# Two transformer blocks on one core: head norm, split and output GEMM of the last block in one stretch; the key and query norms of its projection one tile later

## The chip, the cores and the metric

The kernel runs on one core of a Trainium2 chip. TensorE (PE in the profile) multiplies, VectorE (DVE) and ScalarE (ACT) do elementwise work, SyncE (SP) and GpSimd (POOL) start transfers. The metric is the device time of one execution in microseconds (us); less is better.

## The reference

The reference runs a first block of two layers (mLSTM, window attention, plain attention, MLPs) and then a second block, also of two layers. The change touches only the second block:

```python
for l in range(DEPTH):                       # DEPTH = 2, 512 tokens, width 1024
    x = layer_norm(ALPHA * x + swiglu_half(x, ffn1_w1[l], ffn1_w3[l], ffn1_w2[l]), ln1_g[l], ln1_b[l])
    h = x @ w_in[l]
    (a_u, a_v, b_qkv, b_z, b_beta, b_decay, c_q, c_k, c_v, c_r, c_g) = jnp.split(h, split_at, axis=-1)
    out_a = spatial_gating(jax.nn.gelu(a_u), jax.nn.gelu(a_v), ...)     # 256 wide
    out_b = gated_deltanet(b_qkv, b_z, b_beta, b_decay, ...)            # 512 wide
    out_c = gla(c_q, c_k, c_v, c_r, c_g, ...)                           # 256 wide
    mix = jnp.concatenate([out_a, out_b, out_c], axis=-1) @ w_out[l]
    x = layer_norm(ALPHA * x + mix, ln2_g[l], ln2_b[l])
    x = layer_norm(ALPHA * x + swiglu_half(x, ffn2_w1[l], ffn2_w3[l], ffn2_w2[l]), ln3_g[l], ln3_b[l])
```

Inside `gated_deltanet` the projected q, k, v pass a causal convolution of 4 taps and a silu; q and k are then divided by their length over each head of 64 (`l2_norm`). The results of `gated_deltanet` and `gla` pass `rms_norm_2(o, g) * silu(gate)` over each head of 64; `out_a` has no such norm.

## The kernel before, in words

All activations lie transposed: 128 features on the partitions, tokens along the free axis, so a matrix of width 1024 is eight slices `[128, 512]` (`k` = 0 to 7). The concatenated mixer output is `Y` (a view of `H`, memory `XH`): slices 0 and 1 hold `out_a`, 2 to 5 `out_b`, 6 and 7 `out_c`.

**GEMMs.** Each fp32 product is made of three fast products of rounded operands: high times high, high times low, low times high. So the operand on the token side is *split* by VectorE (`split_input`, lines 336 and 674: a cast to the high part in `arena_r`, then a subtraction that gives the low part in `H_r`), and each weight slab of eight 128x128 tiles is split by ScalarE (`high_up_to`, line 365, `ring_hi`) and VectorE (`split_up_to`, line 374, `ring_r`). Weights arrive through a ring of four slabs; SyncE loads a slab into a slot once TensorE has used up what was there. A GEMM is a list of output tiles (`ftile`: 128 output features x 512 tokens). The first four tiles run *together* (for each `k` all four, 12 matmuls; 96 in all, 4 slabs), so that TensorE can begin with slice 0; each later tile alone takes 8 `k` x 3 = 24 matmuls and one slab. `gemm_pe` runs them in the order of the list; before step `k` it waits for the low part of the slice. `gemm_evac` is the side of ScalarE and VectorE: per tile, weight splits two slabs ahead, any extra work hung on the tile (`beside_act`, `beside_dve`), then the evacuation from PSUM. `beside_pe` runs on TensorE behind the tile's matmuls. `late` work (the silu of the convolution) runs on ScalarE two tiles later. Each engine executes its queue strictly in the order in which the program is written.

**PSUM.** `Banks.take` deals out banks from `banks.first` to 7 in turn; banks below are free for side products. A tile waits, at its first matmul, for the evacuation of the tile that had its bank before.

**Projection** (`in_plan`): tile 0 holds the gates' rows, tiles 1 to 12 the convolved keys (1 to 4), queries (5 to 8) and values (9 to 12), each copied twice by ScalarE (lines 1694 and 1697), convolved by VectorE (three instructions, line 1682) and put through a silu by ScalarE (line 1703); tiles 13 to 25 the rest. Hung beside them is the l2 norm of keys (part 0) and queries (part 1): `l2_squares_act` (ScalarE, line 1715), `l2_sums_pe` (TensorE sums over heads with a block matrix, fp32, line 1723), `l2_roots_act` (ScalarE, Ln then Exp, lines 1729 and 1732) and `l2_scale_dve` (VectorE, line 1739); then the rows of the decay gates (`gate_logs_act`, lines 1781 to 1785; `gate_sums_dve`, from line 1791; `gate_rows_act`, lines 1803 to 1805) and their transposition (`turn_rows_pe`, line 1812), and keys and values turned (`turn_keys_pe`, `turn_values_pe`).

**Around the output product** the stages are: `rec_*` (the recurrence, ending in four PSUM copies into `Y[:, 2..5]`, line 2341) and a barrier; `mix_norm` (built by `head_norm`: squares on ScalarE, line 986; six head sums on TensorE, line 1005; Ln and Exp on ScalarE, lines 992 and 996; two multiplications a slice on VectorE, lines 1013 and 1016) and a barrier; `add_split` (VectorE splits slices 0 to 7, and two slabs); then the `mix_plan` GEMM, whose sums for the layer norm run beside it. A barrier is an engine's drain, an increment of one semaphore and a wait for all three (line 318). The stages are listed by

```python
            add(rec_pe, rec_act, rec_dve)
            add(*mix_norm[l])
            add_split(H, True, LAT)
            add_gemm(mix_plan())
```

Of the kernel before, what the change touches and what calls it, by code (L numbers as in the profile page):

```python
# [15 lines left out]
ALU = mybir.AluOpType  # L16
# [3 lines left out]
P = 128  # L20
D = 1024
# [90 lines left out]
def ftiles(w, cols, kt=KD):  # L112

    return [(w, k, c, P) for c in range(cols[0], cols[1], P) for k in range(kt)]
# [25 lines left out]
def ttiles(w, cols, kt=KD):  # L140

    return [(w, k, c, P) for k in range(kt) for c in range(cols[0], cols[1], P)]
# [6 lines left out]

def stream():  # L150
# [13 lines left out]
    for l in range(2):  # L164
        for f in ("f", None, "g"):
            if f is None:
# [3 lines left out]
                s += ftiles(w, (3088, 3344)) + ftiles(w, (0, 512)) + ttiles(w, (2832, 3088)) + lead(f"out{l}", (0, D), 4)  # L170
# [53 lines left out]
def program(nc, xT_d, vec_d, shared_d, first_d, second_d, gup_d, sguw_d, sgub_d, crow_d, ada_d, w_d, out_d):  # L224
    with ExitStack() as ctx:
# [1516 lines left out]
        def in_plan(l):  # L1742
# [11 lines left out]
            t[7]["beside_pe"] = lambda pe: l2_sums_pe(pe, l, 0)  # L1754
            t[8]["beside_act"] = lambda act: (gate_logs_act(act, l, gates), l2_roots_act(act))
            t[9]["beside_dve"] = lambda dve: (l2_scale_dve(dve, 0), gate_sums_dve(dve, l))
            t[11]["beside_act"] = lambda act: l2_squares_act(act, l, 1)
            t[11]["beside_pe"] = lambda pe: l2_sums_pe(pe, l, 1)
            t[12]["beside_act"] = lambda act: (l2_roots_act(act), gate_rows_act(act))
            t[13]["beside_dve"] = lambda dve: l2_scale_dve(dve, 1)  # L1760
            t[13]["beside_pe"] = lambda pe: turn_rows_pe(pe, l)
            t[14]["beside_act"] = turned_rows_act
            t[15]["beside_pe"] = lambda pe: turn_keys_pe(pe, l)
            t[16]["beside_dve"] = lambda dve: key_rows_dve(dve, l)
            t[18]["beside_pe"] = lambda pe: turn_values_pe(pe, l)
            t[19]["beside_dve"] = value_rows_dve
# [95 lines left out]
        def mix_plan():  # L1862
# [5 lines left out]
            banks.first = 2  # L1868
            tiles = with_sums([ftile(x_x, LAT, "dve", ev_for(m)) for m in range(KD)], "mean")
            banks.first = 0  # L1870
            return together(tiles, 4)
# [447 lines left out]
        def rec_dve(dve):  # L2319
# [20 lines left out]
            for p in range(4):  # L2340
                nc.vector.tensor_copy(Y[:, 2 + p, :], PS[:, 4 + p, :])

        mix_norm = [head_norm([(Y[:, 2 + p, :], Y[:, 2 + p, :], "blk64", 1.0 / 64, "eps2", V("gdn_g", l), zp[:, p, :]) for p in range(4)]
                              + [(Y[:, 6 + p, :], Y[:, 6 + p, :], "blk64", 1.0 / 64, "eps2", V("gla_g", l), rg[:, p, :]) for p in range(2)], SC)
                    for l in range(2)]
# [72 lines left out]
        for l in range(2):  # L2418
# [6 lines left out]
            add(*mix_norm[l])  # L2425
            add_split(H, True, LAT)
# [120 lines left out]
```

## Time and profile before

| what | value |
|---|---|
| time, median of 3 runs | 4081.54 us (4079.99 to 4083.7) |
| the profiled execution: its time / its span | 4082.67 us / 4080.9 us |
| TensorE busy (matmul) | 3850.9 us, 94% of the span |
| VectorE busy | 2098.5 us, 51% |
| ScalarE busy | 1339.0 us, 33% |
| mean granted TensorE clock | 0.943 of full |

The span is what the profiler recorded of the program; the execution's own time is a little more. "Idle before" of an instruction is the time in which its engine stood still ahead of it, with what ended that.

### The profile page before, as it was taken

To read this page: it belongs to the slowest core of one execution; us is meant where nothing else is said; L and a number is where in the kernel's file an instruction comes from. 1 tells how busy PE (TensorE), PEld (TensorE's weight loads), DVE (VectorE), ACT (ScalarE), POOL (GpSimd) and SP (SyncE) were. 2 spreads that over 40 slices of the span, in tenths; PEclk is the share of its full clock that TensorE was granted. 3 is DMA by queue.
4 is the path that set the end of the run, shared out by engine and by line. 5 is a ranking of instruction groups with operands and counts; after the bars stand their busy time and mean duration, and the time that the engine had idled before them with its cause. 6 is when DMAs were issued, how large, how long until landed. Compare 5 with 4: busy or idle time off the path is not lost.

```text
span 4080.9 us, 44567 instructions
## 1 busy us (share of the span) xinstructions
PE 3850.9 (94%) x18548; PEld 3146.9 (77%) x18548; DVE 2098.5 (51%) x3648; ACT 1339.0 (33%) x2034; POOL 86.2 (2%) x164
## 2 busy tenths in 40 slices
PE   8998999999999999999999887999999989779998
PEld 5974489999975688888877565888788868467886
DVE  5936666644465533343365456433633473746335
ACT  5434532221365333222236203222322263123222
POOL 0100001111000000000000000000000000000000
PEclk9997999999999999999999758999999999579999
DMA  6410014433220222232222101222222222002222
GB/s 225 142 42 1 1 50 139 126 124 128 86 72 6 67 98 94 97 111 98 98 83 83 42 1 47 98 94 98 86 98 98 95 76 78 1 24 85 94 98 83
DMA packets 92876, 333.34 MB, mean 82 GB/s; under 512 B 11362, under 2 KB 11522, under 8 KB 92420
## 3 DMA queue, kind: packets, MB, share of 16 engines
q1 hardware_dynamic: 77040, 278.10, 20.3%
q0 software_dynamic: 12800, 41.95, 3.3%
q10 hardware_dynamic: 2836, 10.44, 0.7%
q8 instruction: 147, 2.41, 0.2%
q14 instruction: 53, 0.43, 0.0%
HBM read 328.35 MB, written 2.10 MB: 81 GB/s over the span
## 4 chain that ended last, share of the span: by engine, by line
PE 89%; DVE 6%; ACT 3%; issue 1%; DMA 0%; DVEq 0%; ACTq 0%; SPq 0%
PE PS L505 73%; PE PS L1072 2%; PE PS L507 2%; PE PS L1057 1%; PE PS L1088 1%; PE PS L1060 1%; PE PS L1418 1%; PE PS L2113 0%; PE PS L938 0%; PE PS L1389 0%; PE PS L710 0%; PE PS L1951 0%; PE PS L2116 0%; PE PS L2280 0%; ACT XH L885 0%
## 5 line engine op out<-in xcount | busy, mean ns | idle before, releaser
L505 PE MATMUL PS<-arena_r,ring_hi 128*128 128x512 f32 (+1 forms) x6224 | 2106.1, 377 | 97.3 <-DVE H_r L674 96.9
L505 PE MATMUL PS<-arena_r,ring_r 128*128 128x512 f32 (+1 forms) x4752 | 1782.6, 375 | 0.0
L505 PEld LDWEIGHTS PS<-arena_r,ring_hi 128*128 128x128 f32 x6224 | 1169.2, 189 | 279.3 <-DVE H_r L674 61.1
L505 PE MATMUL PS<-H_r,ring_hi 128*128 128x512 f32 (+1 forms) x3280 | 1232.5, 376 | 0.0
L505 PEld LDWEIGHTS PS<-arena_r,ring_r 128*128 128x128 f32 x4752 | 898.4, 189 | 131.9
L374 DVE TENSOR_TENSOR ring_r<-ring,ring_hi 128x1024 fp32r<-128x1024 f32 x514 | 627.6, 1221 | 670.1 <-ACT ring_hi L365 669.7
L365 ACT ACTIVATE ring_hi<-ring 128x1024 fp32r<-128x1024 f32 x514 | 542.0, 1056 | 908.8 <-DMA ring<-weights_dram 888.9
L505 PEld LDWEIGHTS PS<-H_r,ring_hi 128*128 128x128 f32 x3280 | 623.8, 190 | 95.0 <-issue 2.2
L1648 ACT ACTIVATE arena<-PS 128x512 f32<-128x512 f32 x88 | 52.6, 598 | 531.9 <-PE PS L505 531.9
L1226 DVE SCALAR_TENSOR_TENSOR XH<-PS,mods,XH 128x256 f32<-128x256 f32 (+1 forms) x144 | 68.5, 524 | 237.0 <-PE PS L505 237.0
L1652 DVE SCALAR_TENSOR_TENSOR arena<-arena,PS 128x512 f32<-128x512 f32 x88 | 60.4, 686 | 226.4 <-PE PS L505 226.4
L336 DVE CAST arena_r<-arena 128x512 fp32r<-128x512 f32 (+1 forms) x184 | 74.2, 403 | 198.4 <-ACT arena L1272 195.3
L1271 ACT ACTIVATE arena<-PS 128x384 f32<-128x384 f32 (+1 forms) x96 | 49.9, 520 | 281.1 <-PE PS L505 281.1
L1243 DVE TENSOR_TENSOR arena_r<-arena,arena_r 128x512 fp32r<-128x512 f32 (+1 forms) x184 | 118.9, 646 | 6.4
L1659 DVE SCALAR_TENSOR_TENSOR XH<-XH,PS 128x512 f32<-128x512 f32 x64 | 43.9, 686 | 151.8 <-PE PS L505 151.8
L1072 PE MATMUL PS<-arena 128*128 128x512 f32 (+1 forms) x184 | 98.0, 639 | 3.2 <-ACT arena L1148 3.2
L674 DVE TENSOR_TENSOR H_r<-XH,arena_r 128x512 fp32r<-128x512 f32 (+1 forms) x144 | 91.1, 633 | 4.9
L1088 PEld LDWEIGHTS PS<-con,arena 128*128 128x128 f32 x368 | 43.0, 148 | 64.2 <-issue 47.0
L1103 DVE TENSOR_REDUCE small<-PS 128x1 f32<-128x768 f32 (+3 forms) x80 | 61.7, 771 | 54.5 <-PE PS L1060 40.1
L1682 DVE SCALAR_TENSOR_TENSOR arena<-arena,vec 128x511 f32<-128x511 f32 (+2 forms) x72 | 53.5, 748 | 52.3 <-ACT arena L1697 50.6
L1137 ACT ACTIVATE arena<-PS,small 128x768 f32<-128x768 f32 (+3 forms) x80 | 59.2, 740 | 40.0 <-DVE small L1108 40.0
L336 DVE CAST arena_r<-XH 128x512 fp32r<-128x512 f32 (+1 forms) x144 | 56.3, 391 | 19.7 <-ACTq L318 17.7
(359 smaller groups left out, 3173.9 us busy)
## 6 DMA issues: line engine op xcount, KB each, us to landing
ring<-weights_dram SPq DMA_DIRECT2D x526, 512.0 KB, 3.3
rstd<-ada_later_dram POOLq DMA_DIRECT2D x54, 256.0 KB, 2.9
mean<-ada_later_dram POOLq DMA_DIRECT2D x53, 256.0 KB, 3.0
ada_extra<-ada_later_dram POOLq DMA_DIRECT2D x53, 256.0 KB, 3.0
XH<-xT_dram ACTq DMA_DIRECT2D x1, 3072.0 KB, 20.3
ring<-weights_dram ACTq DMA_DIRECT2D x4, 512.0 KB, 4.3
out_dram<-XH SPq DMA_DIRECT2D x8, 256.0 KB, 2.0
con<-second_dram ACTq DMA_DIRECT2D x1, 1536.0 KB
```

What stands on the lines that cost most here:

```text
L336: return nc.vector.tensor_copy(out, src)
L365: nc.scalar.activation(ring_hi[:, n % RING, :, :], ring[:, n % RING, :, :], ACT.Copy).then_inc(hi_ready.sem, 1)
L374: nc.vector.tensor_tensor(ring_lo[:, slot, :, :], ring[:, slot, :, :], ring_hi[:, slot, :, :].bitcast(F32), ALU.subtract).then_inc(lo_read ...
L505: ins = pe.matmul(PS[:, o.bank, 0:hi - lo], w[:, 0, :], x, **flags)
L507: ins = pe.matmul(PS[:, o.bank, 0:t["n"] * P], x, w.rearrange("p a b -> p (a b)"), **flags)
L674: nc.vector.tensor_tensor(H_r[:, k, lo:hi], x, x_hi.bitcast(F32), ALU.subtract).then_inc(xlo_ready.sem, 1)
L1072: ins = pe.matmul(PS[0:g["m"], 6 + gi % 2, :], g["v"](kts[t]), turned[gi % 2][:, t, :], start=(t == 0), stop=(t == len(kts) - 1))
L1088: ins = pe.transpose(turned_ps, p_tile, C("ident"))
L1103: v_link(dve, nc.vector.tensor_reduce(col(i, 0), s_all(i, g), AX, ALU.max))
L1226: ins = nc.vector.scalar_tensor_tensor(out=X[:, m, a:b], in0=ps[:, a - lo:b - lo], scalar=mods[:, l, s, gate + m:gate + m + 1], in1=X[:, m ...
L1243: nc.vector.tensor_tensor(h_lo(lo, hi), h(lo, hi), h_hi(lo, hi).bitcast(F32), ALU.subtract).then_inc(hidden_ready.sem, 1)
L1652: return nc.vector.scalar_tensor_tensor(out=h[:, m, :], in0=h[:, m, :], scalar=0.5, in1=ps, op0=ALU.mult, op1=ALU.mult)
```

## The change

Four edits, all in the second block.

1. *Weight stream and order.* A list `MIX_ORDER` gives the order in which the output GEMM takes its eight slices; the weight tiles are streamed in that order.
2. *One stretch.* `mix_norm` with its barrier and `add_split` are replaced by one stage without a barrier: `mix_first_sums_pe`, `mix_act`, `mix_dve`. VectorE splits slices 0 and 1, then norms, gates and splits the other six one after the other. TensorE makes the first four head sums, then enters the GEMM; the last two are made inside it, ahead of its step 2 (`beside_pe_at`).
3. *PSUM.* The GEMM's tiles use banks 4 to 7 in place of 2 to 7.
4. *Projection.* Sums, roots, scaling and all turned rows, keys and values are hung one tile later; squares and the gates' own work stay.

```diff
+MIX_ORDER = [0, 1, 6, 7, 2, 3, 4, 5]
...
-                s += ftiles(w, (3088, 3344)) + ftiles(w, (0, 512)) + ttiles(w, (2832, 3088)) + lead(f"out{l}", (0, D), 4)
+                s += ftiles(w, (3088, 3344)) + ftiles(w, (0, 512)) + ttiles(w, (2832, 3088))
+                s += [(f"out{l}", k, c, P) for k in MIX_ORDER for c in range(0, 4 * P, P)]
+                s += [(f"out{l}", k, c, P) for c in range(4 * P, D, P) for k in MIX_ORDER]
...
-            t[7]["beside_pe"] = lambda pe: l2_sums_pe(pe, l, 0)
-            t[8]["beside_act"] = lambda act: (gate_logs_act(act, l, gates), l2_roots_act(act))
-            t[9]["beside_dve"] = lambda dve: (l2_scale_dve(dve, 0), gate_sums_dve(dve, l))
+            t[8]["beside_pe"] = lambda pe: l2_sums_pe(pe, l, 0)
+            t[8]["beside_act"] = lambda act: gate_logs_act(act, l, gates)
+            t[9]["beside_act"] = lambda act: l2_roots_act(act)
+            t[9]["beside_dve"] = lambda dve: gate_sums_dve(dve, l)
+            t[10]["beside_dve"] = lambda dve: l2_scale_dve(dve, 0)
             t[11]["beside_act"] = lambda act: l2_squares_act(act, l, 1)
-            t[11]["beside_pe"] = lambda pe: l2_sums_pe(pe, l, 1)
-            t[12]["beside_act"] = lambda act: (l2_roots_act(act), gate_rows_act(act))
-            t[13]["beside_dve"] = lambda dve: l2_scale_dve(dve, 1)
-            t[13]["beside_pe"] = lambda pe: turn_rows_pe(pe, l)
-            t[14]["beside_act"] = turned_rows_act
-            t[15]["beside_pe"] = lambda pe: turn_keys_pe(pe, l)
+            t[12]["beside_pe"] = lambda pe: l2_sums_pe(pe, l, 1)
+            t[12]["beside_act"] = lambda act: gate_rows_act(act)
+            t[13]["beside_act"] = lambda act: l2_roots_act(act)
+            t[14]["beside_dve"] = lambda dve: l2_scale_dve(dve, 1)
+            t[14]["beside_pe"] = lambda pe: turn_rows_pe(pe, l)
+            t[15]["beside_act"] = turned_rows_act
+            t[16]["beside_pe"] = lambda pe: turn_keys_pe(pe, l)
...
-            banks.first = 2
-            tiles = with_sums([ftile(x_x, LAT, "dve", ev_for(m)) for m in range(KD)], "mean")
+            banks.first = 4
+            tiles = with_sums([ftile(lambda k, lo, hi: x_x(MIX_ORDER[k], lo, hi), LAT, "dve", ev_for(m)) for m in range(KD)], "mean")
             banks.first = 0
+            tiles[0]["beside_pe_at"] = {2: mix_last_sums_pe}
...
+        def mix_first_sums_pe(pe):
+
+            for i in range(4):
+                pe.wait_ge(mx_sq.sem, mx_sq.next("pe"))
+                pe.matmul(PS[:, i, :], C("blk64"), sq_mix[i], start=True, stop=True).then_inc(mx_sum.sem, 1)
+
+        def mix_last_sums_pe(pe):
+
+            for i in range(4, 6):
+                pe.wait_ge(mx_sq.sem, mx_sq.next("pe"))
+                pe.wait_ge(mx_std.sem, mx_std.at("pe", i - 4))
+                pe.matmul(PS[:, i - 4, :], C("blk64"), sq_mix[i], start=True, stop=True).then_inc(mx_sum.sem, 1)
+            mx_std.advance("pe", 6)
+
+        def mix_act(act):
+
+            for i in range(6):
+                nc.scalar.activation(sq_mix[i], Y[:, MIX_ORDER[2 + i], :], ACT.Square).then_inc(mx_sq.sem, 1)
+            high_up_to(act, Splits.high + 1)
+            for group in (range(4), range(4, 6)):
+                for i in group:
+                    act.wait_ge(mx_sum.sem, mx_sum.next("act"))
+                    ins = nc.scalar.activation(sq_mix[i], PS[:, i % 4, :], ACT.Ln, bias=V("eps2"), scale=1.0 / 64)
+                a_link(act, ins)
+                for i in group:
+                    nc.scalar.activation(sq_mix[i], sq_mix[i], ACT.Exp, scale=-0.5).then_inc(mx_std.sem, 1)
+            high_up_to(act, Splits.high + 1)
+
+        def mix_dve(dve, l):
+
+            (lo, hi), = LAT
+            for k in MIX_ORDER[:2]:
+                split_input(dve, H, True, k, lo, hi)
+            for i, k in enumerate(MIX_ORDER[2:]):
+                y, gain, gate = Y[:, k, :], V("gla_g" if k >= 6 else "gdn_g", l), rg[:, k - 6, :] if k >= 6 else zp[:, k - 2, :]
+                dve.wait_ge(mx_std.sem, mx_std.next("dve"))
+                v_link(dve, nc.vector.scalar_tensor_tensor(out=y, in0=y, scalar=gain, in1=sq_mix[i], op0=ALU.mult, op1=ALU.mult))
+                v_link(dve, nc.vector.tensor_tensor(y, y, gate, ALU.mult))
+                split_input(dve, H, True, k, lo, hi)
+                if i in (1, 4):
+                    split_up_to(dve, Splits.at + 1)
...
-            add(*mix_norm[l])
-            add_split(H, True, LAT)
+            add(mix_first_sums_pe, mix_act, lambda e, l=l: mix_dve(e, l), barrier=False)
+            split_tiles_of(LAT)
             add_gemm(mix_plan())
```

**TensorE's queue at the output GEMM.** Before, behind the recurrence's last product (line 2301), all six head sums stand ahead of the GEMM's first step:

```order
L2293 MATMUL PS<-arena,XH 128x64 x8
L2301 MATMUL PS<-arena 64x128 x4
L2301 MATMUL PS<-XH,arena 64x128 x4
L1005 MATMUL PS<-arena,con 128x512 x6
L505 MATMUL PS<-arena_r_51,ring_hi 128x512
L505 MATMUL PS<-H_r_49,ring_hi 128x512
```

After it, line 505 has become 510, and the sums are lines 2359 and 2366; between these two rows stand the 24 matmuls of the GEMM's steps 0 and 1:

```order
L2310 MATMUL PS<-XH,arena 64x128 x4
L2359 MATMUL PS<-arena,con 128x512 x4
L510 MATMUL PS<-arena_r_51,ring_hi 128x512
...
L510 MATMUL PS<-arena_r_51,ring_r_50 128x512
L2366 MATMUL PS<-arena,con 128x512 x2
L510 MATMUL PS<-arena_r_51,ring_hi 128x512
```

Two of the six sums have moved behind the first quarter of the four tiles' work.

**VectorE's queue there.** Before, six pairs of multiplications, then the splits, a weight slab (line 374) behind every third slice:

```order
L1013 SCALAR_TENSOR_TENSOR XH<-XH,vec,arena 128x512
L1016 TENSOR_TENSOR XH<-XH,arena 128x512
...
L336 CAST arena_r_51<-XH 128x512
L674 TENSOR_TENSOR H_r_49<-XH,arena_r_51 128x512
...
L374 TENSOR_TENSOR ring_r_50<-ring,ring_hi 128x1024
```

After it (336, 374, 674 have become 341, 379, 679; the multiplications are lines 2391 and 2392) the queue opens with the splits of slices 0 and 1, and each later slice has its four instructions in a row:

```order
L341 CAST arena_r_51<-XH 128x512
L679 TENSOR_TENSOR H_r_49<-XH,arena_r_51 128x512
L2391 SCALAR_TENSOR_TENSOR XH<-XH,vec,arena 128x512
L2392 TENSOR_TENSOR XH<-XH,arena 128x512
L341 CAST arena_r_51<-XH 128x512
L679 TENSOR_TENSOR H_r_49<-XH,arena_r_51 128x512
L379 TENSOR_TENSOR ring_r_50<-ring,ring_hi 128x1024
```

What TensorE waits for at step `k` is now the `k`-th such group, and no longer the end of all six pairs.

**ScalarE's queue in the projection**, from the end of the gates' logs (tile 8) on. Before, the roots of part 0 follow at once:

```order
L1785 ACTIVATE rstd<-rstd,vec 8x512
L1729 ACTIVATE arena<-PS,vec 128x512 x4
L1732 ACT_TABLE_LOAD
L1732 ACTIVATE arena<-arena 128x512 x4
L1694 ACTIVATE arena<-PS 128x512
L1697 ACTIVATE arena<-PS,vec 128x512
L1703 ACT_TABLE_LOAD
L1703 ACTIVATE arena<-arena 128x512
L365 ACTIVATE ring_hi<-ring 128x1024
```

After it (1694, 1697, 1703, 1729, 1732, 365 have become 1699, 1702, 1708, 1734, 1737, 370), tile 8's evacuation and tile 9's silu and slab come first, and the Ln of the roots needs its table loaded again:

```order
L1793 ACTIVATE rstd<-rstd,vec 8x512
L1699 ACTIVATE arena<-PS 128x512
L1702 ACTIVATE arena<-PS,vec 128x512
L1708 ACT_TABLE_LOAD
L1708 ACTIVATE arena<-arena 128x512
L370 ACTIVATE ring_hi<-ring 128x1024
L1734 ACT_TABLE_LOAD
L1734 ACTIVATE arena<-PS,vec 128x512 x4
L1737 ACT_TABLE_LOAD
L1737 ACTIVATE arena<-arena 128x512 x4
```

In the whole program ScalarE loads a table 95 times in place of 83: four more in each layer's projection, two more in each layer's mix.

## Rows read from the trace of the kernel before

**Rows 1.** The page: busy time, share and instructions of each engine.

```profile
PE 3850.9 (94%) x18548; PEld 3146.9 (77%) x18548; DVE 2098.5 (51%) x3648; ACT 1339.0 (33%) x2034; POOL 86.2 (2%) x164
```

**Rows 2.** Timeline, output product, first layer: start, duration, engine, instruction, [idle before].

```profile
2459.87 8.19 PE L1005 MATMUL PS<-arena,con 128*128 128x512 f32 x12 [3.37 <-ACT arena L986]
...
2481.03 0.76 PE L505 MATMUL PS<-arena_r,ring_hi 128*128 128x512 f32 x1 [12.97 <-DVE H_r L674]
...
2510.65 0.59 PE L387 MATMUL PS<-scratch,con 128*128 128x512 f32 x1
```

**Rows 3.** Windows around the GEMM's start: us, PE, PEld, DVE, ACT, POOL, clock, DMA.

```profile
2481.00:2486.00 5.00, 4.97 (x12) 3.94 (x13) 4.86 (x9) 0.72 (x1) 0.00 (x0) 0.50 0.00 0
2486.00:2506.00 20.00, 20.00 (x90) 16.56 (x89) 9.52 (x14) 3.19 (x3) 0.00 (x0) 1.00 0.24 79
```

**Rows 4.** Timeline of TensorE in the projection, first layer.

```profile
2165.92 3.59 PE L1723 MATMUL PS<-arena,con 128*128 128x512 f32 x8
...
2195.72 5.37 PE L1723 MATMUL PS<-arena,con 128*128 128x512 f32 x8 [4.43 <-ACT arena L1715]
...
2211.84 0.60 PE L1812 MATMUL PS<-con,arena 128*128 128x128 f32 x4
```

**Rows 5.** The chain that ended last, same place: start, duration, what.

```profile
2201.09 10.91 PE PS L505 x48
```

**Rows 6.** Timeline of ScalarE between the recurrence and the GEMM.

```profile
2459.10 2.19 ACT L986 ACTIVATE arena<-XH 128x512 f32<-128x512 f32 x4 [3.74 <-DVEq L318]
...
2463.66 0.63 ACT L986 ACTIVATE arena<-XH 128x512 f32<-128x512 f32 x1 [1.08 <-PE PS L1005]
...
2465.60 3.58 ACT L992 ACTIVATE arena<-PS,vec 128x512 f32<-128x512 f32 x6
...
2470.49 3.23 ACT L996 ACTIVATE arena<-arena 128x512 f32<-128x512 f32 x6
...
2479.72 2.01 ACT L365 ACTIVATE ring_hi<-ring 128x1024 fp32r<-128x1024 f32 x2 [6.00 <-DVEq L318]
```

**Rows 7.** Timeline of VectorE at the same place.

```profile
2471.22 0.75 DVE L1013 SCALAR_TENSOR_TENSOR XH<-XH,vec,arena 128x512 f32<-128x512 f32 x1 [12.19 <-ACT arena L996]
2472.01 0.69 DVE L1016 TENSOR_TENSOR XH<-XH,arena 128x512 f32<-128x512 f32 x1
...
2479.77 0.43 DVE L336 CAST arena_r<-XH 128x512 fp32r<-128x512 f32 x1
...
2480.84 0.42 DVE L336 CAST arena_r<-XH 128x512 fp32r<-128x512 f32 x1
...
2482.97 1.22 DVE L374 TENSOR_TENSOR ring_r<-ring,ring_hi 128x1024 fp32r<-128x1024 f32 x1
```

**Rows 8.** Timeline, the same place in the second layer.

```profile
3618.76 2.19 ACT L986 ACTIVATE arena<-XH 128x512 f32<-128x512 f32 x4 [3.74 <-DVEq L318]
...
3670.63 1.02 PE L387 MATMUL PS<-scratch,con 128*128 128x512 f32 x2
```

**Rows 9.** Timeline of ScalarE in the projection, first layer.

```profile
2174.00 2.37 ACT L1729 ACTIVATE arena<-PS,vec 128x512 f32<-128x512 f32 x4
...
2179.78 0.57 ACT L1694 ACTIVATE arena<-PS 128x512 f32<-128x512 f32 x1
...
2180.95 1.28 ACT L1703 ACT_TABLE_LOAD   x1
...
2183.73 0.58 ACT L1694 ACTIVATE arena<-PS 128x512 f32<-128x512 f32 x1
...
2206.93 0.63 ACT L1803 ACTIVATE arena<-mean 8x512 f32<-8x512 f32 x1
```

**Rows 10.** Timeline of VectorE in the projection, first layer.

```profile
2185.00 2.49 DVE L1739 SCALAR_TENSOR_TENSOR arena<-arena 128x512 f32<-128x512 f32 x4
2187.55 0.48 DVE L1791 MEMSET arena<- 128x512 f32 x1
...
2191.15 2.30 DVE L1682 SCALAR_TENSOR_TENSOR arena<-arena,vec 128x511 f32<-128x511 f32 x3
```

More of the change, by code:

```diff
@@ L1753, in in_plan @@
             t[7]["beside_act"] = lambda act: l2_squares_act(act, l, 0)
-            t[7]["beside_pe"] = lambda pe: l2_sums_pe(pe, l, 0)
-            t[8]["beside_act"] = lambda act: (gate_logs_act(act, l, gates), l2_roots_act(act))
-            t[9]["beside_dve"] = lambda dve: (l2_scale_dve(dve, 0), gate_sums_dve(dve, l))
-            t[11]["beside_act"] = lambda act: l2_squares_act(act, l, 1)
-            t[11]["beside_pe"] = lambda pe: l2_sums_pe(pe, l, 1)
-            t[12]["beside_act"] = lambda act: (l2_roots_act(act), gate_rows_act(act))
-            t[13]["beside_dve"] = lambda dve: l2_scale_dve(dve, 1)
-            t[13]["beside_pe"] = lambda pe: turn_rows_pe(pe, l)
-            t[14]["beside_act"] = turned_rows_act
-            t[15]["beside_pe"] = lambda pe: turn_keys_pe(pe, l)
-            t[16]["beside_dve"] = lambda dve: key_rows_dve(dve, l)
-            t[18]["beside_pe"] = lambda pe: turn_values_pe(pe, l)
-            t[19]["beside_dve"] = value_rows_dve
+            t[8]["beside_pe"] = lambda pe: l2_sums_pe(pe, l, 0)
[3 more added lines that the diff above has]
+            t[10]["beside_dve"] = lambda dve: l2_scale_dve(dve, 0)
+            t[11]["beside_act"] = lambda act: l2_squares_act(act, l, 1)
+            t[12]["beside_pe"] = lambda pe: l2_sums_pe(pe, l, 1)
[5 more added lines that the diff above has]
+            t[16]["beside_pe"] = lambda pe: turn_keys_pe(pe, l)
+            t[17]["beside_dve"] = lambda dve: key_rows_dve(dve, l)
+            t[19]["beside_pe"] = lambda pe: turn_values_pe(pe, l)
+            t[20]["beside_dve"] = value_rows_dve
             return together(t, 4)
@@ L2341, in rec_dve @@
                 nc.vector.tensor_copy(Y[:, 2 + p, :], PS[:, 4 + p, :])
-        mix_norm = [head_norm([(Y[:, 2 + p, :], Y[:, 2 + p, :], "blk64", 1.0 / 64, "eps2", V("gdn_g", l), zp[:, p, :]) for p in range(4)]
-                              + [(Y[:, 6 + p, :], Y[:, 6 + p, :], "blk64", 1.0 / 64, "eps2", V("gla_g", l), rg[:, p, :]) for p in range(2)], SC)
-                    for l in range(2)]
+        mx_sq, mx_sum, mx_std = (signal(n) for n in ("mix_squares_ready", "mix_sums_ready", "mix_roots_ready"))
@@ new lines, in program @@
+        sq_mix = [area(SC + 512 * i, 512) for i in range(6)]
+        def mix_first_sums_pe(pe):
[8 more added lines that the diff above has]
+            mx_std.advance("pe", 6)
```

## The prediction

> **What bounds the kernel now.** The page first: TensorE is busy for 94% of the span, the others for about half or less [rows 1]. So time comes back only where TensorE stands still or runs at half clock. The timeline of TensorE around the two edited places shows where that is. At the output product of the first layer it begins the head sums at 2459.87, ends them 8.19 us later, and then stands for 12.97 us until the low part of the first slice is there; the GEMM starts at 2481.03 [rows 2]. It starts at half clock: 0.50 up to 2486, 1.00 behind it, with 12 matmuls in the first 5 us against 90 in the next 20 [rows 3]. In the projection it waits 4.43 us for the squares of part 1 (the queries), and the four sums behind that take 5.37 us where those of part 0 took 3.59 [rows 4]: the clock again. A matmul at full clock takes 10.91/48 = 0.227 us [rows 5], a single tile 24 of them = 5.45 us, the four tiles together 96 = 21.8 us. The end of that unit before is the start of the sum behind tile 4 less one tile: 2510.65 - 5.45 = 2505.2 [rows 2], 46.1 us after the first square at 2459.10 [rows 6]. In the second layer it is 3670.63 - 5.45 - 3618.76 = 46.4 us [rows 8]. Behind the unit nothing is edited but the banks, so this length is what the change can shorten.
>
> **The output product, step by step** (first layer, absolute times). *ScalarE*: four squares take 2.19 us, a single one 0.63, so each costs 0.52 when they follow each other [rows 6]. Six in a row end at 2462.3, one weight slab (2.01 for two [rows 6]) at 2463.3, a table load of 1.28 [rows 9] at 2464.6. The four Ln (six take 3.58, so 0.58 each [rows 6]) would end at 2467.0. *TensorE*: the six sums before ended at 2459.87 + 8.19 = 2468.06 [rows 2]; the last ones run at full clock at 3.59/4 = 0.9 each [rows 4], so the fourth ended at about 2466.3, if the clock rises when it did; at half clock all through (the square that waited for sum 1 began at 2463.66 [rows 6], 3.8 us after the first sum, or 1.7 to 1.9 a sum) it is 2467.1. With the first, the fourth Ln ends at 2467.2, the Exp table is there at 2468.5, and VectorE begins 0.73 us after the first Exp, as before (2470.49 to 2471.22 [rows 6, 7]): at 2469.25.
>
> *VectorE* splits slices 0 and 1 from 2459.2 on, long before. A normed slice is a chain: first multiplication 0.79 (2471.22 to 2472.01), the second 0.69 and some 0.05 for its wait, cast and subtraction 1.07 (2479.77 to 2480.84) [rows 7]: 2.60 us a slice, with the low part visible 0.1 later. A weight slab adds 1.22 less 0.08 of overlap. Low parts of the six are then ready at 2471.95, 2474.55, (slab) 2478.3, 2480.9, 2483.5, (slab, ready 2484.6) 2487.3.
>
> *TensorE*: GEMM steps 0 and 1 from 2466.2 on, 5.45, to 2471.65; the last two sums, about 1.8, to 2473.4 (their roots' banks are free since 2469.7); then steps of 12 x 0.227 = 2.72 us. Step 2 starts at 2473.5 (slice ready 2471.95), 3 at 2476.3, 4 at 2479.0 (2478.3), 5 at 2481.7 (2480.9), 6 at 2484.6 (the slab decides), 7 at 2487.4 (2487.3). End 2490.1, or 31.0 us after the first square. The two engines run neck and neck: 2.60 + a share of two slabs against 2.72. The second pair of roots costs ScalarE two more loads and is due at 2480.8 for slice 4; from the sums' end at 2473.4 it needs 1.28 + 1.2 + 1.3 + 1.1 = 4.9, so 2.5 us are to spare. The full clock from the start of the GEMM is no extra term: it is inside the 31.0. In the second layer the same chain, counted from its first square, gives the same 31.0, since VectorE's chain, which starts from the ScalarE queue, sets it. The term is 46.1 - 31.0 = **15.1** and 46.4 - 31.0 = **15.4 us**, together 30.5.
>
> *Four banks*: tile 4 needs the bank of tile 0. VectorE is through with slice 7 at 2487.2, then has two slabs to split (2.4) and evacuates tile 0 by 2490.3; TensorE asks at 2490.1. I take nothing; if VectorE is late here it costs that lateness, in full.
>
> **The projection, first layer.** What moves off TensorE's path: 4.43 us of wait and 5.37 - 3.59 = 1.8 of half clock [rows 4]. What takes its place is ScalarE, whose queue now holds two more table loads for each of the two parts. Its chain: gate logs end at 2174.00. Tile 8's two copies and the load behind them begin 1.17 apart, table, silu and slab take 2183.73 - 2180.95 = 2.78: 2177.95. Roots took 2179.78 - 2174.00 = 5.78 [rows 9], plus a table 1.30: 2185.0. Tile 9's copies, table, silu, slab 3.95: 2189.0. Now VectorE: tile 9's convolution is over, the slab 2190.2, the scaling 2187.55 - 2185.00 = 2.55 [rows 10]: 2192.7, and ScalarE's squares of part 1, at the head of its queue since 2191.5, wait for it (they share a buffer). Squares to 2194.9, copies 1.07, silu and slab 1.5: 2197.5. Gate rows, three at 0.65 [rows 9] and two tables: 2202.0. Copies, table, silu, slab: 2205.95. Roots 7.1: **2213.1**.
>
> TensorE: from 2165.92 tile 8, sums (3.45), tiles 9 to 12, sums, tiles 13 and 14: 5.45 x 7 + 3.45 x 2 puts the end of tile 14 at 2211.0; the squares of part 1 are long there. But `turn_rows_pe` overwrites a sum's bank and waits for the last root: a new wait of 2.1 us, behind which the GEMM's tiles are queued. Before, that turning began at 2211.84 [rows 4] with one tile fewer done. So it comes 1.3 later with 5.45 more behind it: a gain of **4.15 us** a layer, 8.3 in two. Without the new wait it would be 6.2 a layer. Bounds for a gap of this size: nothing beyond itself, or the 1.8 of half clock that followed the gap of 4.43. I take nothing, since it is half as long. Slabs: tile 12's is split by 2190.2 and needed at 2191.2; tile 11 to 16's others have more. The gates' sums (2191.15 - 2187.55 = 3.6 [rows 10]) now stand before and not behind the scaling and end before tile 9's copies.
>
> The table loads are where a page speaks against this change. In the trace a load, a silu and a weight slab together take 2.78 us [rows 9], which leaves no room beside the load's 1.28. The Trainium skill (ScalarE: Activation LUTs, What ACT_TABLE_LOAD costs) puts every switch at about 2.66 us, 1283 ns of load plus a drain of about 1380 ns. By that rule ScalarE would be late with everything here; by the row it is not, and the sum goes by the row.
>
> **Sum.** 30.5 + 8.3 = 38.8 us. Against the profiled execution, 4082.67, that is 4043.9; it lay 1.1 above the median of the runs, so **4043 us**.
>
> **Rivals.**
> - *Forecast*: 33 to 43 us gained, 4038 to 4048. It takes in both bounds of the gap (3.6 less), the turning's wait gone (4.2 more), the fourth sum late, and a VectorE chain 0.3 a slice longer or shorter. 0.66.
> - *The projection's wait only moves*: if ScalarE or VectorE are 4 us later than I have them (the chain has over thirty instructions without slack, and one late slab of tile 12 stops TensorE), the turning takes all that the sums gave. For it: before, ScalarE was already the one waited for. Against: each duration is a row of this stretch. 30.5 gained: 4051. 0.14.
> - *VectorE cannot feed the unit*: a wait of more than 0.1 a slice goes straight into the unit's end, twice over where the evacuation of tile 0 is late too. 3 to 5 us a layer lost: 4050. 0.13.
> - *Half clock all through the unit (the other side)*: if the small waits keep the clock from rising, the four sums end at 2467.1, and 96 matmuls at 5/12 = 0.42 us (12 in 5 us [rows 3]) and two sums at 1.7 take 43.7: end 2510.9, 5.7 later than before in each layer. With the projection's 8.3 the kernel is 3 us slower, 4084. It decides from about 100 matmuls a layer at half clock. Against: the clock rose within the six sums before, and those stood in worse gaps. 0.02 in full; 0.03 for one layer or part of it, 4050 to 4065.
> - *A switch of tables costs a drain too*: a stretch of nine loads, 1.4 more each, would turn the rows 12 us later in each layer, and put VectorE's start in the unit 2.8 later: 38.8 - 24 - 5.6 = 9 gained, 4073. The rule behind it is the page named above. 0.02.
>
> **Numbers.** Time 4043. The first three cases and the bounds give 4036 to 4054, which leaves less than 2 in 10 outside. A measurement of this kernel tells 0.2% (8 us) from nothing: faster 0.96, same 0.03, slower 0.01.
>
> **What would show it.** In the changed trace: the sum behind tile 4 of the output product comes 31.0 + 5.45 = 36.5 us after the first square in both layers; no wait of TensorE over 1 us between them; clock 1.00 from the GEMM's first step; the wait at the sums of part 1 gone; a wait of about 2 us at the turning of the rows. It would be wrong if slices come slower than 2.7 us each, if the clock falls in the unit, or if the projection has a wait for a weight slab or a longer one at the turning.

## The result, and the profile after

| what | before | after |
|---|---|---|
| time, median | 4081.47 us (4079.99 to 4083.7, 4 runs) | 4044.84 us (4036.41 to 4045.94, 4 runs) |
| the profiled execution: its time / its span | 4082.67 / 4080.9 us | 4045.87 / 4044.1 us |
| mean granted TensorE clock | 0.943 | 0.946 |

The ratio is 0.9909, with an interval from 0.9896 to 0.9921: the kernel is faster by 36.6 us. The forecast was 4043 us, with a range of 4036 to 4054. The first line of the page after the change, as [rows 1]:

```profile
PE 3848.6 (95%) x18548; PEld 3142.1 (78%) x18548; DVE 2100.2 (52%) x3648; ACT 1354.6 (33%) x2046; POOL 86.1 (2%) x164
```

TensorE and VectorE did the same instructions. ScalarE did 12 more, the table loads, and was busy 1354.6 - 1339.0 = 15.6 us longer, 1.30 for each.

**The output product, first layer.** The timeline of TensorE, against [rows 2]:

```profile
2455.59 6.67 PE L2359 MATMUL PS<-arena,con 128*128 128x512 f32 x8 [3.37 <-ACT arena L2372]
...
2467.56 1.88 PE L2366 MATMUL PS<-arena,con 128*128 128x512 f32 x4
...
2491.37 1.02 PE L392 MATMUL PS<-scratch,con 128*128 128x512 f32 x2
```

Between the first sums and the last row no line of TensorE carries a bracket of idle time: the wait of 12.97 us is gone. The windows from the GEMM's first matmul on, against [rows 3] (us, PE, PEld, DVE, ACT, POOL, clock, DMA):

```profile
2461.60:2466.60 5.00, 5.00 (x22) 3.93 (x21) 1.57 (x3) 4.80 (x8) 0.00 (x0) 1.00 0.00 0
2466.60:2490.60 24.00, 24.00 (x102) 18.83 (x102) 23.31 (x34) 10.09 (x11) 0.00 (x0) 1.00 0.25 88
```

The clock is full at once, and neither engine has idle time to speak of: TensorE is busy for 24.00 and VectorE for 23.31 of 24.00 us. ScalarE at the same place, against [rows 6]:

```profile
2454.81 3.23 ACT L2372 ACTIVATE arena<-XH 128x512 f32<-128x512 f32 x6 [3.74 <-DVEq L323]
...
2463.00 1.28 ACT L2380 ACT_TABLE_LOAD   x1
2464.30 2.19 ACT L2380 ACTIVATE arena<-arena 128x512 f32<-128x512 f32 x4
```

The first square is at 2454.81, so the sum behind tile 4 (line 392) comes 2491.37 - 2454.81 = 36.56 us after it, where it took 51.55 before. VectorE, against [rows 7]:

```profile
2464.96 0.75 DVE L2391 SCALAR_TENSOR_TENSOR XH<-XH,vec,arena 128x512 f32<-128x512 f32 x1 [7.88 <-ACT arena L2380]
2465.75 0.69 DVE L2392 TENSOR_TENSOR XH<-XH,arena 128x512 f32<-128x512 f32 x1
2466.47 0.43 DVE L341 CAST arena_r<-XH 128x512 fp32r<-128x512 f32 x1
2466.93 0.69 DVE L679 TENSOR_TENSOR H_r<-XH,arena_r 128x512 fp32r<-128x512 f32 x1
2467.54 0.74 DVE L2391 SCALAR_TENSOR_TENSOR XH<-XH,vec,arena 128x512 f32<-128x512 f32 x1
```

It begins 10.15 us after the first square, and a slice takes 2467.54 - 2464.96 = 2.58. The second layer, against [rows 8]:

```profile
3598.55 3.23 ACT L2372 ACTIVATE arena<-XH 128x512 f32<-128x512 f32 x6 [3.74 <-DVEq L323]
...
3634.97 1.02 PE L392 MATMUL PS<-scratch,con 128*128 128x512 f32 x2
```

That is 36.42 us, from 51.87.

**The projection, first layer.** TensorE's timeline, against [rows 4]:

```profile
2170.91 3.59 PE L1728 MATMUL PS<-arena,con 128*128 128x512 f32 x8
...
2196.13 3.60 PE L1728 MATMUL PS<-arena,con 128*128 128x512 f32 x8
...
2212.99 0.66 PE L1820 MATMUL PS<-con,arena 128*128 128x128 f32 x4 [2.36 <-ACT arena L1737]
```

The sums of part 1 wait for nothing and run at full clock; the turning of the rows (line 1820) waits 2.36 us for the last root. ScalarE behind tile 12, ahead of that turning:

```profile
2205.72 1.28 ACT L1734 ACT_TABLE_LOAD   x1
2207.01 2.42 ACT L1734 ACTIVATE arena<-PS,vec 128x512 f32<-128x512 f32 x4
2209.45 1.28 ACT L1737 ACT_TABLE_LOAD   x1
2210.75 2.19 ACT L1737 ACTIVATE arena<-arena 128x512 f32<-128x512 f32 x4
```

From a load's start to the next activation is 1.29 or 1.30 us.

**Where the 36.8 us between the two profiled spans lie.** Three lengths are used from here on. **A** is from the first sum of part 0 to the turning of the rows. **B** is from there to the first square of the output product: the other projection tiles and the recurrence, which no edit changes. **C** is from that square to the sum behind tile 4. A tile of 5.45 us is added to or taken from A and B (and the stretch ahead of A) where a kernel has its sums or its turning one tile earlier or later, so that the same work is compared: A always holds tiles 9 to 14 or as many, B what the changed kernel has there.

| stretch | before | after | gained |
|---|---|---|---|
| start to A | 2165.92 | 2165.46 | 0.46 |
| layer 1: A | 45.92 | 42.08 | 3.84 |
| layer 1: B | 241.81 | 241.82 | -0.01 |
| layer 1: C | 51.55 | 36.56 | 14.99 |
| behind C to A of layer 2 | 819.53 | 818.11 | 1.42 |
| layer 2: A | 45.84 | 42.08 | 3.76 |
| layer 2: B | 237.29 | 241.54 | -4.25 |
| layer 2: C | 51.87 | 36.42 | 15.45 |
| behind C to the end | 410.27 | 409.13 | 1.14 |
| sum | 4080.9 | 4044.1 | 36.80 |

The edited stretches gained 38.04. B of layer 2, where nothing was edited, gave back 4.25, and the other unedited stretches together are 3.01 shorter. The experiments went there too.

### The profile page after: what moved, and what is told of

Read it like the earlier page. It is cut to its first block, busy times and chain, and to the rows that moved or that the text cites. A ratio compares the mean times of both kernels' runs of the same rounds, so it can differ in the third digit from the quotient of the medians.

```text
span 4044.1 us, 44571 instructions
## 1 busy us (share of the span) xinstructions
PE 3848.6 (95%) x18548; PEld 3142.1 (78%) x18548; DVE 2100.2 (52%) x3648; ACT 1354.6 (33%) x2046; POOL 86.1 (2%) x164
## 4 chain that ended last, share of the span: by engine, by line
PE 90%; DVE 4%; ACT 4%; issue 1%; DMA 0%; DVEq 0%; ACTq 0%; SPq 0%
PE PS L510 73%; PE PS L1077 2%; PE PS L512 2%; PE PS L1062 1%; PE PS L1093 1%; PE PS L1065 1%; PE PS L1423 1%; PE PS L2122 1%; PE PS L1942 0%; PE PS L1943 0%; PE PS L943 0%; PE PS L1394 0%; PE PS L715 0%; PE PS L1960 0%; PE PS L2125 0%
```

## The experiments

All ran beside the kernel before, in four jobs; two kernels whose "before in its job" is the same number ran in the same job. The lengths are those of each profiled execution.

| kernel | time us (runs) | before in its job | ratio [95%] | A, layers 1 / 2 | B | C |
|---|---|---|---|---|---|---|
| e1_projection_only | 4079.42 (12) | 4079.31 | 0.9997 [0.9983, 1.0011] | 42.08 / 42.08 | 241.80 / 241.91 | 51.77 / 51.59 |
| e11_projection_again | 4080.16 (11) | 4080.04 | 1.0003 [0.9992, 1.0014] | 42.10 / 42.10 | 242.11 / 241.89 | 51.59 / 51.59 |
| e9_before_again | 4079.05 (11) | 4080.04 | 0.9992 [0.9982, 1.0002] | 45.94 / 47.33 | 237.47 / 239.00 | 51.84 / 51.69 |
| e2_mix_only | 4047.17 (6) | 4079.31 | 0.9931 [0.9908, 0.9954] | 45.95 / 45.67 | 241.94 / 241.14 | 36.29 / 36.47 |
| e8_after_again | 4045.95 (6) | 4079.31 | 0.9922 [0.9899, 0.9945] | 42.07 / 42.09 | 241.94 / 241.90 | 36.46 / 36.30 |
| e4_roots_stay | 4053.44 (6) | 4079.31 | 0.9939 [0.9918, 0.996] | 40.79 / 40.80 | 245.85 / 246.04 | 36.53 / 36.50 |
| e5_gate_left_out | 4046.52 (4) | 4080.29 | 0.9918 [0.9902, 0.9933] | 42.08 / 42.08 | 241.71 / 241.65 | 36.36 / 36.10 |
| e6_gate_twice | 4052.0 (4) | 4080.29 | 0.9932 [0.9917, 0.9947] | 42.08 / 42.08 | 241.83 / 237.23 | 40.90 / 40.63 |
| e7_plain_order | 4046.24 (4) | 4080.29 | 0.9917 [0.99, 0.9933] | 42.07 / 42.08 | 241.96 / 241.78 | 36.47 / 36.35 |
| e3_turns_later | 4039.35 (4) | 4080.29 | 0.99 [0.9885, 0.9915] | 39.55 / 39.55 | 240.53 / 240.08 | 36.28 / 36.27 |
| e10_turns_later_again | 4040.69 (4) | 4080.04 | 0.99 [0.9887, 0.9914] | 39.56 / 39.56 | 239.51 / 239.94 | 36.27 / 36.33 |
| e12_projection_turns_later | 4067.22 (12) | 4080.59 | 0.9972 [0.9962, 0.9981] | 39.55 / 39.55 | 240.35 / 239.81 | 51.93 / 51.73 |

**The two parts, each alone.** `e1_projection_only` is the kernel before with edit 4, `e2_mix_only` the changed kernel without it:

```diff
# e1: the kernel before, and of the diff only the block
+            t[8]["beside_pe"] = lambda pe: l2_sums_pe(pe, l, 0)
...
+            t[16]["beside_pe"] = lambda pe: turn_keys_pe(pe, l)
# e2: the changed kernel, with this block as it was
```

> The projection's edit alone; the output product as before. Theory (the sums of part 1 no longer wait, a new wait at the turning of the rows takes a third of it back): from the first of part 0's sums to the turning 47.5 us with one tile more inside, so 3.8 us gained in each layer, 7.6 in all: 4074. Rival (the sums' wait is paid again further on in the projection, or the gain needs the other edit): within 2 us of before, 4080 to 4082.

> The output product's edit alone; the projection as before. Theory: from the first square to the sum behind tile 4 of the output product 36.5 us in both layers in place of 51.6 and 51.9, so 30.4 gained: 4051. Rival (part of the 36.6 us by which the spans differ comes from elsewhere, from the clock of the unchanged stages): the two lengths are the same as in the changed kernel but the time is off by more than 3 us from 4051, and this kernel and the one with the projection alone do not add up to the changed one.

Each part shortens its own stretch by what it does in the whole: A is 42.08 in e1 and in the changed kernel, C is 36.3 to 36.5 in e2. For the time, the output product alone gives 32.1 us and is 1.2 us behind the changed kernel of the same job (e8). That is 3.8 us less than the 4051 expected, with the lengths as expected, so its rival is borne out: part of the difference comes from stretches that no edit touches. (Its lengths are those of an execution of 4055.0 us, the second longest of its six.) The projection alone gives nothing (0.9997), the time of its rival. So the gain of A, 3.8 us a layer, did not reach the end. I ran it again later, beside a second profile of the kernel before.

**The changed kernel again**, to see what repeats:

> The changed kernel itself once more, for its spread and for the clock of the stretches that the change does not touch. Theory (in the second layer the units stage between the turning and the output product ran partly at full clock in the trace of before and at half clock in that of the changed kernel, which hid some 4 us of the gain, and this is chance): the two edited lengths repeat within 0.2 us, while the stretch from the turning to the first square of the second layer is 237 to 242 us long and the total varies with it, 4036 to 4046. Rival (the edits bring this stretch to half clock each time): it is 241.5 in every run of a kernel with the edits and 237 (tile 14 taken off) in every one without.

A, B and C repeat within 0.4 us, and the time within 1.2. B is near 241.9 in both layers, as the rival has it for kernels with the edits. But B is 241.81 in layer 1 of the kernel before, 241.94 in layer 1 of e2 and 237.23 in layer 2 of e6, so the rival does not hold in general.

**The roots stay where they were.** The changed kernel, with ScalarE's roots back at tiles 8 and 12, which saves it four table loads a layer:

```diff
-            t[8]["beside_act"] = lambda act: gate_logs_act(act, l, gates)
-            t[9]["beside_act"] = lambda act: l2_roots_act(act)
+            t[8]["beside_act"] = lambda act: (gate_logs_act(act, l, gates), l2_roots_act(act))
...
-            t[12]["beside_act"] = lambda act: gate_rows_act(act)
-            t[13]["beside_act"] = lambda act: l2_roots_act(act)
+            t[12]["beside_act"] = lambda act: (l2_roots_act(act), gate_rows_act(act))
```

> The changed kernel, but ScalarE takes the roots where it took them before: in tile 8's turn behind the gates' logs and in tile 12's ahead of the gate rows; sums, scaling and turnings stay one tile later. This takes back the four added table loads of each layer's projection. Theory (ScalarE's queue, with its added loads, is what the turning of the rows waits for): the wait of 2.36 us at the turning is gone in both layers, ScalarE waits under 1 us for the sums, 4.7 us gained against the changed kernel: 4040. Rival (TensorE waits there for something else, such as the rows of the gates or a weight slab): a wait of 1 us or more stays, under 2 us gained.

A miss. The wait at the turning goes (A is 1.3 shorter and not 2.36, since a wait of 0.94 us for a weight slab has come into it), but B is 4.0 longer, and the kernel is 7.5 us slower than the changed one in the same job. ScalarE in this kernel:

```profile
2193.63 0.63 ACT L1708 ACTIVATE arena<-arena 128x512 f32<-128x512 f32 x1 [3.66 <-DVE arena L1687]
...
2197.23 2.20 ACT L1720 ACTIVATE arena<-arena 128x512 f32<-128x512 f32 x4 [2.03 <-DVE arena L1744]
...
2215.31 1.04 ACT L370 ACTIVATE ring_hi<-ring 128x1024 fp32r<-128x1024 f32 x1
```

Its silu waits 3.66 us for VectorE's convolution and its squares 2.03 for the scaling, so the roots and rows of tile 12 come later and the weight slab behind them is split at 2215.31. TensorE:

```profile
2217.66 0.50 PE L510 MATMUL PS<-arena_r,ring_hi 128*128 128x512 f32 x1 [2.36 <-DVE ring_r L379]
```

The wait went from the turning to a weight slab, 2.36 us in both. But the windows behind the two waits differ. First this kernel, then the changed one:

```profile
2218.00:2223.00 5.00, 5.00 (x16) 3.95 (x15) 4.67 (x6) 2.21 (x4) 0.00 (x0) 0.66 0.00 0
```

```profile
2213.00:2218.00 5.00, 5.00 (x24) 4.24 (x25) 1.66 (x2) 4.99 (x7) 0.00 (x0) 1.00 0.06 22
```

After a pause of the same length the clock fell here (0.66, 16 matmuls in 5 us) and not there (1.00, 24). That makes 8 matmuls or 1.8 us, and with the wait of 2.36 about the 4.0 by which B grew. Over both layers A and B are 5.5 us longer than in e8, and of the other 3.7 us between the two spans (4053.2 and 4044.0) 3.2 lie ahead of A in the first layer, where the two kernels are alike.

**The turnings one tile later.** The changed kernel, with the rows, keys and values turned one tile later still, so that the last root is there in time:

```diff
-            t[14]["beside_pe"] = lambda pe: turn_rows_pe(pe, l)
-            t[15]["beside_act"] = turned_rows_act
-            t[16]["beside_pe"] = lambda pe: turn_keys_pe(pe, l)
+            t[15]["beside_pe"] = lambda pe: turn_rows_pe(pe, l)
+            t[16]["beside_act"] = turned_rows_act
+            t[17]["beside_pe"] = lambda pe: turn_keys_pe(pe, l)
...
-            t[19]["beside_pe"] = lambda pe: turn_values_pe(pe, l)
-            t[20]["beside_dve"] = value_rows_dve
+            t[20]["beside_pe"] = lambda pe: turn_values_pe(pe, l)
+            t[21]["beside_dve"] = value_rows_dve
```

> The changed kernel with everything from the turning of the rows on hung one tile later again (rows behind tile 15, keys 17, values 20). Theory (ScalarE's last root is 2.4 us late for the turning and for nothing else): the wait is gone because a tile of 5.45 us lies ahead of it, no new one appears, 4.7 us gained against the changed kernel: 4040. Rival (the lateness of ScalarE shows at the next thing TensorE needs from it, the weight slab of tile 16): a wait at that tile's first matmul, under 2 us gained.

The wait at the turning is gone from TensorE's waits and A is 2.53 shorter. B is 1.3 to 1.5 shorter as well, although a smaller wait has come into it, at the place that the rival named, the slab of tile 16:

```profile
2217.81 0.50 PE L510 MATMUL PS<-arena_r,ring_hi 128*128 128x512 f32 x1 [1.12 <-DVE ring_r L379]
```

The expectation that no new wait appears was wrong. Of the 3.8 us by which A + B is shorter in layer 1 the two waits explain 2.36 - 1.12 = 1.24, so the time comes out near the 4040 expected, but not by the wait alone. At 4039.35 us it is the fastest version, 6.9 us below e7 of the same job, whose A, B and C are those of the changed kernel.

**Who bounds the unit.** Three kernels change only VectorE's work on the slices or their order. `e5_gate_left_out` leaves out the multiplication by the gates (its output is that of ungated heads), `e6_gate_twice` multiplies by them twice, `e7_plain_order` takes slices 0 to 7 in plain order.

```diff
# e5 leaves this line out, e6 has it twice
                 v_link(dve, nc.vector.tensor_tensor(y, y, gate, ALU.mult))
# e7
-MIX_ORDER = [0, 1, 6, 7, 2, 3, 4, 5]
+MIX_ORDER = [0, 1, 2, 3, 4, 5, 6, 7]
```

> The changed kernel without the multiplication of the normed slices by their gate (the outputs lack the gates). It makes VectorE's chain 0.72 us a slice shorter. Theory (TensorE is the one that sets the unit's length now, VectorE is just ahead of it): the length from the first square to the sum behind tile 4 stays within 0.4 us of 36.5. Rival (VectorE's chain sets it): it shrinks by 2 to 4 us in each layer.

> The changed kernel with the gate's multiplication done twice (the outputs hold the gates squared). It makes VectorE's chain 0.72 us a slice longer, 4.4 in six slices. Theory (TensorE and VectorE run neck and neck): VectorE becomes the bound at once, TensorE waits at the steps behind slice 6, and the length grows by 3.5 to 4.6 us in each layer: 4052 to 4054. Rival (VectorE has slack that the estimate did not see): under 1.5 us a layer. Rival 2 (the small waits bring the clock down): more than 6 us a layer, and a granted clock under 0.9 inside the unit.

> The changed kernel with the slices in their plain order, 0 to 7, so that the two of the GLA branch come last and not first of the normed ones. Theory (all six are there when the barrier falls, so their order among themselves is worth nothing): 36.5 us again in both layers, the time of the changed kernel. Rival (the order matters, through the recurrence's copies that end last): 0.5 us or more a layer.

With 6 x 0.69 = 4.1 us less for VectorE, C is 0.2 to 0.3 shorter: TensorE is then the bound. With 4.1 more it is 4.3 longer, all of it, and the granted clock in the unit stays at 1.00 in both layers. So the two engines stand neck and neck. TensorE's waits in e6 show how the work comes through:

```profile
2476.82 0.50 PE L510 MATMUL PS<-arena_r,ring_hi 128*128 128x512 f32 x1 [1.22 <-DVE H_r L679]
2480.12 0.50 PE L510 MATMUL PS<-arena_r,ring_hi 128*128 128x512 f32 x1 [0.28 <-DVE H_r L679]
2484.64 0.47 PE L510 MATMUL PS<-arena_r,ring_hi 128*128 128x512 f32 x1 [1.51 <-DVE ring_r L379]
```

The order of the slices is worth nothing: C is 36.47 and 36.35 in e7, and the time 4046.24 against 4045.95 in another job.

**The kernel before, the projection and the best version again:**

> The kernel before, profiled and timed a second time, to see how far its own execution varies. Theory 'the unchanged stretch has two lengths': all stretches that no edit touches repeat within 0.3 us except the one from the turning of the rows to the first square of the output product, which is near 237.3 or near 242 us in either layer; the times of its runs spread by 4 us or more, 4076 to 4086. Rival 'it is a property of this kernel's layer 2': again 242.7 less 5.4 in layer 2 and 242 in layer 1, as in the first profile, within 0.3 us. Edited lengths as in the first profile: 51.6 to 51.9 us from the first square to the sum behind tile 4.

> The projection's edits alone once more. Theory 'they gain 3.8 us a layer, and the unchanged stretch behind them hid it in the first profile': the time is 4071 to 4076, and tile 8 to the turning is again 3.8 us a layer shorter than in the kernel before. Rival 'in the kernel before the gain is given back later whatever the clock does': the time is again within 2 us of the kernel before and the stretch from turning to first square is 241.8 in both layers.

> The version with the turnings one tile later once more, in more rounds. Theory 'the wait of 2.36 us at the turning was real cost': 6 to 8 us below the changed kernel's 4045, so 4037 to 4040, and again 285 to 285.5 us from tile 8 to the first square in both layers. Rival 'its first time was a lucky phase of the clock in the unchanged stretch': that length comes out at 289 again in one layer or both and the time is 4043 to 4046.

The kernel before differs from itself. B was 241.81 and 237.29 in its first profile, now 237.47 and 239.00, so it isn't a matter of the layer, and I was wrong that there are just two lengths; the stretch between the layers, 819.53 then, is 817.14 now. A of layer 2 is 47.33, where it was 45.84: the wait ahead of the sums of part 1 is 4.43 us again, but the sums behind it take 6.75 us at the lower clock, where they took 5.27. Its own runs in this job span 4059.37 to 4086.24 us. With edit 4 alone B is 242.11 and 241.89, and again the time is that of before (1.0003). The forecast of 4071 to 4076 for it was wrong, and both signs of its rival came true. The best version repeats, 4040.69 us, with the shorter B in both layers; time and length (284.5 and 285.0 from tile 8 on) miss the ranges written for it by under 1 us.

So A + B, the work from the first sums to the output product, is what the projection's edits are to be judged by. In six layers without them (before, e9, e2) it is 283.1 to 287.9, mean 285.9. In fourteen with them as in the change, thirteen lie between 283.6 and 284.2 and one, in e6, at 279.3. In the four of e3 and e10 it is 279.1 to 280.1. A is shorter in every profile, by 3.8 a layer in most. Over both lengths 2.0 is left, or 2.3 with the one in e6, and that is less than the 4.8 by which the six layers without the edits differ among themselves.

**The last test** takes that without the output product: the kernel before with edit 4 and the later turnings of e3.

> The projection's edits alone, with the turnings one tile later still, so that TensorE does not wait at the turning. In the two runs of the projection alone the length from tile 8 to the first square of the output product was 289.3 us in all four layers, and the time equal to before's. Theory 'the wait at the turning costs itself and also leaves the clock of the unchanged stretch in its longer course': that length is 284.5 to 285.5 us in both layers, and the time 4070 to 4074 us. Rival 'the clock's course behind the turning has nothing to do with the wait': the length is 286 to 290 us and differs between layers, with a time of 4075 to 4079. Rival 'edits of the projection are worth nothing without the shorter mix': 4079 to 4081.

A + B is 279.9 and 279.4, as expected, and the time is 13.4 us below the kernel before, where edit 4 alone gave nothing; it is even below what was forecast. A and B don't hold all of that: of the 14.1 us between the spans of e11 and e12 they have 8.9, and 5.6 lie in the stretches ahead of A and behind C, where the two kernels are alike (C is 0.5 longer). Within B the granted clock shows a difference. First e11, then e12, layer 2, both from 170 to 150 us ahead of the first square (3616.78 and 3603.91):

```profile
3446.78:3466.78 20.00, 18.97 (x80) 9.82 (x78) 11.37 (x28) 3.69 (x5) 0.00 (x0) 0.56 0.05 19
```

```profile
3433.91:3453.91 20.00, 16.69 (x93) 9.76 (x91) 10.25 (x26) 5.15 (x9) 0.00 (x0) 0.75 0.07 26
```

The groups by line of the recurrence's first stage show what it costs, again first e11 (3430 to 3500), then e12 (3420 to 3490):

```profile
L2112 PE MATMUL PS<-arena,con 8*128 8x512 f32 x8 | 7.3, 1012 | 0.5 <-ACTq L318 0.5
```

```profile
L2112 PE MATMUL PS<-arena,con 8*128 8x512 f32 x8 | 5.4, 764 | 0.5 <-ACTq L318 0.5
```

The same eight matmuls, 1.9 us apart. TensorE runs small matmuls there, with waits between them (from 2328 to 2348 of the changed kernel it is busy for 10.98 of 20.00 us), and the granted clock is between 0.50 and 0.59 in the windows from 2288 to 2430. Which part of the stretch runs at full clock differs from kernel to kernel and, in the kernel before, from run to run.

One run has the shorter B with the wait in place, layer 2 of e6. Its turning, and then the window from 170 to 150 us ahead of its first square (3598.47):

```profile
3361.24 0.66 PE L1820 MATMUL PS<-con,arena 128*128 128x128 f32 x4 [2.36 <-ACT arena L1737]
```

```profile
3428.47:3448.47 20.00, 17.72 (x102) 11.96 (x101) 8.89 (x24) 4.52 (x8) 0.00 (x0) 0.75 0.07 26
```

In the changed kernel the same turning has the same wait, at 3357.01, and the same window has a clock of 0.65 with 81 matmuls. Up to the end of B, e6 differs from the changed kernel only by its longer C in layer 1, which brings it to this place 4.2 us later. B is 4.3 us shorter.

## Why the prediction held, and where it didn't

- **The output product**: 15.1 and 15.4 forecast, 14.99 and 15.45 measured. VectorE was to begin 10.15 us after the first square and did; a slice was to take 2.60 and takes 2.58; the sum behind tile 4 was to come at 36.5 and comes at 36.56 and 36.42. The full clock from the GEMM's first matmul held, and so did "neck and neck", which e5 and e6 show from both sides. *VectorE cannot feed the unit* and *half clock all through the unit* are refuted by the windows.
- **Behind the unit** the sum had nothing. The changed kernel is shorter there than e1 and e11, by 1.4 to 1.6 us between the layers and by 0.9 behind layer 2. That isn't shown to come from the edits: with the output product as before, e9 has 817.1 and e12 817.2 us between the layers against 818.1, and e12 has 408.7 behind layer 2 against 409.1. One piece of the variation can be read at the next layer norm. TensorE waits 6.63 us there, and starts at half clock; the six us behind that wait, in layer 2 of e1 and in layer 2 of the changed kernel:

```profile
3696.38:3702.38 6.00, 6.00 (x15) 4.71 (x16) 5.86 (x10) 2.99 (x4) 0.00 (x0) 0.53 0.01 3
```

```profile
3662.67:3668.67 6.00, 6.00 (x19) 4.84 (x20) 5.86 (x10) 2.99 (x4) 0.00 (x0) 0.68 0.01 3
```

 And in one run of the kernel before (e9), layer 1 and layer 2:

```profile
2533.91:2539.91 6.00, 6.00 (x21) 4.85 (x22) 5.86 (x10) 3.00 (x4) 0.00 (x0) 0.76 0.00 0
3694.52:3700.52 6.00, 6.00 (x14) 4.75 (x15) 5.86 (x10) 2.99 (x4) 0.00 (x0) 0.50 0.01 3
```

 After the same wait the same six us hold from 14 to 21 matmuls, and the widest difference is between two layers of one execution.
- **The projection** was forecast at 4.15 a layer. A gained 3.84 and 3.76: the wait at the turning is 2.36, not 2.1, and the rest was close. The rival that the wait only moves is wrong for A. The step that failed is the next one, in the sum: a gain "a layer, 8.3 in two" takes it that what A gains reaches the end, so that B, which has no edit, keeps its length. It does not. The whole of edit 4 is worth about 2 a layer by A + B, and between nothing (e1, e11) and 1.2 us in all (e8 against e2) by the medians, instead of 8.3.
- **The total** came out at 36.6, and at 4079.31 - 4045.95 = 33.4 when it was measured again, against 38.8. That it lies so near is in part luck: the projection brought less than its 8.3, and stretches that no edit touches, on which the sum had nothing, came out shorter. C gives 30.4 us from before to after and 30.6 from e1 to e8, as forecast, while the medians give the output product 32.1 us (e2) and 4079.42 - 4045.95 = 33.5 (e1 to e8). With the later turnings, across two jobs, they give it 4067.22 - 4039.35 = 27.9 (e12 to e3). So the median of one edit moves by a few us through the unedited stretches, either way.
- **The tables.** The Trainium skill (ScalarE: Activation LUTs, What ACT_TABLE_LOAD costs) puts a switch at 2.66 us with its drain. The trace doesn't agree: 1.29 to 1.30 from a load to the next activation, and 15.6 us for twelve. These rows refute the rival *A switch of tables costs a drain too*.
- **What isn't settled**: why the turning without its wait goes with the shorter B (six layers of six in e3, e10, e12) and the turning with its wait with the longer one (thirteen of fourteen). The wait alone doesn't decide it. Layer 2 of e6 has it and is short, and it differs from the others by the moment at which TensorE comes there; in the kernel before, B is 237.3 and 237.5 behind a pause of 4.43 and 4.44 us, in one layer of each of its two profiles. So the moment is a rival that one layer speaks for, and no kernel was made to try it: none shifts the moment step by step with the wait in place. Nor is it shown why the unedited stretches ahead of A and behind C are 5.6 us shorter in e12 than in e11. e4, which has its pause at the slab, is no help, since its half clock behind that pause lies in B too.

## What to carry to other kernels

Where a stage that prepares an operand slice by slice stands between barriers ahead of a GEMM, let each slice go its whole way at once and let the GEMM start with the slices that need nothing; the gain is then found by writing both engines' times per slice side by side, and it ends where they meet. When a wait is pushed from one place to the next, try one place more: here one more tile halved it (2.36 to 1.12 us) and the kernel was 6.9 us faster, more than the wait accounts for. Where TensorE runs at half clock for part of the time, measure a small edit over the stretch behind it too, in several executions.

## What the hardware did that I had not expected

- The same instructions in a stretch that runs in part at half clock took from 237.2 to 242.1 us, and what differs in the windows is the granted clock (0.56 or 0.75 in one of 20 us). The kernel before ran from 4060.33 to 4087.79 us in one job, 0.7% of the span, with a mean granted clock of 0.950 in the shortest execution and 0.941 in the longest; the changed one ran from 4044.27 to 4048.0 in that job and from 4036.41 to 4045.94 in the first. The Trainium skill (TensorE: Matmul & The Clock Gate, What's actually happening) says that how many matmuls run at half clock when a kernel starts varies from run to run of the same kernel. The runs here show such a variation in the middle of a kernel too.
- A pause of 2.36 us cost its own length in one kernel and 1.8 us of half clock more in another.
